# One inference step of a hybrid mLSTM and short-convolution decoder: the sample C update with its three split terms in 96 contraction rows

## What was changed

For a group of four sequences there are 32 sample tokens, so the three terms fit side by side in 96 contraction rows. For group 0 the key side `kw_sample[:, 0]` holds [high; low; high] and the value side `v_sample[:, 0]` [high; high; low]; for group 1 the keys are [low; high; high], and the values again [high; high; low]. One product of 96 rows then gives all three terms for one sequence and one half of the keys. `kw_sample` and `v_sample` are written in pieces of 32 partitions: ScalarE writes four pieces of each per head where it wrote one operation each, VectorE two each where it wrote one each. k_T no longer holds the sample columns twice. The mask per sequence is `member_of_group` (96 rows, 4 columns), and the normaliser's product becomes two (one per group) with `count_once`, which leaves out the repeated high part.

```diff
-            kwm = tile(st, "kw_masked", [2 * TS, NB // 2, DK], F32R)
+            kwm = tile(st, "kw_masked", [3 * TG, NB // 2, DK], F32R)
...
-            kws = tile(st, "kw_sample", [2 * TS, DK], F32R)
+            kws = tile(st, "kw_sample", [3 * TG, 2, DK], F32R)
...
-            vsh = tile(st, "v_sample_high", [2 * TS, DV], F32R)
-            vsl = tile(st, "v_sample_low", [TS, DV], F32R)
+            vs = tile(st, "v_sample", [3 * TG, 2, DV], F32R)
...
-            kT = tile(st, "k_T", [P, GB, T + TS])
+            kT = tile(st, "k_T", [P, GB, T])
...
-                    g.tensor_tensor(kwm[:, b % 4, :], kws[:].bitcast(F32), onehot[:, b:b + 1].bitcast(F32).to_broadcast([2 * TS, DK]),
+                    g.tensor_tensor(kwm[:, b % 4, :], kws[:, b // BG, :].bitcast(F32),
+                                    member[:, b % BG:b % BG + 1].to_broadcast([3 * TG, DK]),
                                     ALU.mult).then_inc(s_kwm, 1)
...
-                        if out.shape[2] > T:
-                            ins = a.activation(out[:, b, T:], tmp[:, b, TP:T], func,
-                                               bias=biasT[:, ds(col + GB * h + b, 1)])
...
-                        a.activation(kws[:], M[1][:, DK:2 * DK], ACT.Copy,
-                                     scale=wkcol[:, 3, ds(h, 1)]).then_inc(s_kw, 1)
+                        for i, (lead, again) in enumerate(((0, 2), (1, 2))):
+                            tok = slice(TG * i, TG * i + TG)
+                            for r in (lead, again):
+                                ins = a.activation(kws[TG * r:TG * r + TG, i, :], M[1][tok, DK:2 * DK], ACT.Copy,
+                                                   scale=wkcol[tok, 3, ds(h, 1)])
+                        ins.then_inc(s_kw, 1)
...
-                        a.activation(vsh[:], M[1][:, DV:2 * DV], ACT.Copy).then_inc(s_vt, 1)
+                        for i in range(2):
+                            for r in range(2):
+                                ins = a.activation(vs[TG * r:TG * r + TG, i, :], M[1][TG * i:TG * i + TG, DV:2 * DV],
+                                                   ACT.Copy)
+                        ins.then_inc(s_vt, 1)
...
-                        up = slice(TS, 2 * TS)
-                        v.scalar_tensor_tensor(kws[up, :], M[1][up, DK:2 * DK], wkcol[up, 3, ds(h, 1)],
-                                               kws[up, :].bitcast(F32), ALU.mult, ALU.subtract).then_inc(s_kwl, 1)
+                        for i in range(2):
+                            tok = slice(TG * i, TG * i + TG)
+                            low = slice(TG * (1 - i), TG * (1 - i) + TG)
+                            ins = v.scalar_tensor_tensor(kws[low, i, :], M[1][tok, DK:2 * DK], wkcol[tok, 3, ds(h, 1)],
+                                                         kws[tok, i, :].bitcast(F32), ALU.mult, ALU.subtract)
+                        ins.then_inc(s_kwl, 1)
...
-                        v.tensor_tensor(vsl[:], M[1][0:TS, DV:2 * DV], vsh[0:TS, :].bitcast(F32),
-                                        ALU.subtract).then_inc(s_vsl, 1)
+                        for i in range(2):
+                            tok = slice(TG * i, TG * i + TG)
+                            ins = v.tensor_tensor(vs[2 * TG:3 * TG, i, :], M[1][tok, DV:2 * DV],
+                                                  vs[tok, i, :].bitcast(F32), ALU.subtract)
+                        ins.then_inc(s_vsl, 1)
...
-                        m = 2 * nk if n == 3 else nk
                         c = (n % 2) * width + P * d
-                        ins = pe.transpose(M[n // 2][0:m, c:c + P], src[:, d, k0:k0 + m], ident[:])
+                        ins = pe.transpose(M[n // 2][0:nk, c:c + P], src[:, d, k0:k0 + nk], ident[:])
...
-                        product(M[3][0:NB, 0:DK], onehot[:], kws[:]).then_inc(s_np, 1)
+                        for i in range(2):
+                            ins = product(M[3][0:NB, 0:DK], count[:, BG * (1 - i):BG * (1 - i) + NB], kws[:, i, :],
+                                          start=i == 0, stop=i == 1)
+                        ins.then_inc(s_np, 1)
...
-                                product(out, kwm[:, b % 4, P * d:P * d + P], vsh[:], True, False)
-                                ins = product(out, kwm[0:TS, b % 4, P * d:P * d + P], vsl[:], False, True)
+                                ins = product(out, kwm[:, b % 4, P * d:P * d + P], vs[:, b // BG, :])
```

More of the change, by code:

```diff
@@ L59, in build @@
     TO = T - T0
+    BG, TG = NB // 2, TS // 2
     KB = D // P
@@ L142, in build @@
         smask = tile(heads, "sample_mask", [TS, NB, DS])
-        onehot = tile(heads, "onehot", [2 * TS, NB], F32R)
+        member = tile(heads, "member_of_group", [3 * TG, BG])
+        count = tile(heads, "count_once", [3 * TG, 3 * BG], F32R)
         fold = tile(heads, "fold", [2 * TS, TS])
@@ L163, in build @@
             fgr = tile(st, "fg_row", [H, T])
-            seqs = tile(st, "sequence_of", [2 * TS, 2, NB])
+            seqs = tile(st, "sequence_of", [3 * TG, 3, BG])
             e1r = tile(st, "e1_row", [H, T])
@@ L168, in build @@
             a1r = tile(st, "a1_row", [H, T])
-            wkr = tile(st, "wk_row", [H, T + TS])
+            wkr = tile(st, "wk_row", [H, T])
             wir = tile(st, "wint_row", [H, NB, DS])
@@ L265, in build @@
         s_gz = sem("gate_w_zeroed")
+        s_cz = sem("count_once_zeroed")
         s_ghl = sem("gate_w_split")
@@ L481, in _ @@
             const(g.affine_select(out=seqs[:], in_=seqs[:], compare_op=ALU.is_ge, fill=0.0, base=0,
-                                  pattern=[[-TS, 2], [-DS, NB]], channel_multiplier=1))
+                                  pattern=[[-TG, 3], [-DS, BG]], channel_multiplier=1))
             const(g.memset(keep[:, 0:1], 0.0))
@@ L491, in _ @@
             const(g.affine_select(out=seqs[:], in_=seqs[:], compare_op=ALU.is_ge, fill=0.0, base=DS - 1,
-                                  pattern=[[TS, 2], [DS, NB]], channel_multiplier=-1))
+                                  pattern=[[TG, 3], [DS, BG]], channel_multiplier=-1))
             const(g.tensor_tensor(fold[:], ident[:, 0:TS], ident[:, TS:2 * TS], ALU.add))
+            g.memset(count[:].bitcast(F32), 0.0).then_inc(s_cz, 1)
             pool.wait_ge(s_const, 17)
-            const(g.tensor_tensor(onehot[:], seqs[:, 0], seqs[:, 1], ALU.add))
+            pool.wait_ge(s_cz, 1)
+            const(g.tensor_tensor(count[:, BG:2 * BG], seqs[:, 0], seqs[:, 1], ALU.add))
+            const(g.tensor_tensor(member[:], seqs[:, 0], seqs[:, 1], ALU.add))
+            pool.wait_ge(s_const, 20)
+            const(g.tensor_tensor(member[:], member[:], seqs[:, 2], ALU.add))
             g.memset(pick[:], 0.0).then_inc(s_pick, 1)
@@ L511, in _ @@
             with pool.Fori(0, H) as h:
+                pool.wait_ge(s_const, 21)
                 pool.wait_ge(s_kwl, h + 1)
@@ L972, in exponents @@
                 v.tensor_scalar(wkr[:, 0:TP], arw[:, 0:TP], rows[:, TP - 1:TP], None, ALU.subtract)
[L973 to L976, removed]
+                row(v.tensor_tensor(samp(wkr), samp(arw), mx[:, :, DS - 1:DS].to_broadcast([H, NB, DS]), ALU.subtract))
             def decays():
@@ L989, in _ @@
             for n, (k0, nk) in enumerate(KT):
-                m = 2 * nk if n == 3 else nk
                 v.tensor_copy(acol[0:nk, n, :], M[0][0:nk, n * H:(n + 1) * H])
-                v.tensor_scalar(wkcol[0:m, n, :], M[0][0:m, (4 + n) * H:(5 + n) * H], DK ** -0.5, None, ALU.mult)
+                v.tensor_scalar(wkcol[0:nk, n, :], M[0][0:nk, (4 + n) * H:(5 + n) * H], DK ** -0.5, None, ALU.mult)
             v.tensor_copy(deccol[:], M[0][0:NB, 8 * H:9 * H]).then_inc(s_rowc, 1)
@@ L1339, in _ @@
                 for m, r in enumerate((arw, wkr)):
-                    m2 = 2 * nk if n == 3 and r is wkr else nk
-                    pe.transpose(M[0][0:m2, (4 * m + n) * H:(4 * m + n + 1) * H], r[:, k0:k0 + m2], ident[0:H, 0:H])
+                    pe.transpose(M[0][0:nk, (4 * m + n) * H:(4 * m + n + 1) * H], r[:, k0:k0 + nk], ident[0:H, 0:H])
             pe.transpose(M[0][0:NB, 8 * H:9 * H], decr[:], ident[0:H, 0:H]).then_inc(s_rowT, 1)
@@ L1400, in _ @@
                         by_token(kT, DV, s_vtr)
-                        pe.wait_ge(s_const, 19)
-                        product(M[3][0:NB, 0:DK], onehot[:], kws[:]).then_inc(s_np, 1)
+                        pe.wait_ge(s_const, 21)
+                        for i in range(2):
+                            ins = product(M[3][0:NB, 0:DK], count[:, BG * (1 - i):BG * (1 - i) + NB], kws[:, i, :],
+                                          start=i == 0, stop=i == 1)
+                        ins.then_inc(s_np, 1)
                     if p == 18:
```

## What the kernel has to compute

```
z = rmsnorm(x) @ w_in + b_in          # 2048 -> 11272 columns: q, k, v, gates, o, u, c, b, ga, gb
h, state = mlstm(q, k, v, ig, lf)     # 4 heads, DK = DV = 256
merged = sigmoid(ga) * (h_a @ p_a) + sigmoid(gb) * (y_b @ p_b)
x = x + merged @ w_o
x = x + relu(rmsnorm(x) @ w_up)**2 @ w_down
```

```
C_new = decay * C + einsum('bhs,bhsd,bhse->bhde', wk, k, v)    # per sequence: 8 tokens, 256 keys x 256 values
n_new = decay * n + einsum('bhs,bhsd->bhd', wk, k)
```

## Where the time went without the edit

| what | us |
|---|---|
| median of three runs | 1912.34 |
| lowest and highest run | 1911.05, 1912.5 |
| profiled execution: span from the first to the last instruction | 1911.0 |
| TensorE busy in it | 1889.9 (99%) |
| VectorE, ScalarE, GpSimd busy | 941.6, 689.5, 34.5 |
| mean granted TensorE clock | 0.997 of full speed |

### One profiled run, no edit

How to read it: one execution, slowest core, us unless ns; L and a number is a source line. 1 busy time by engine, 2 the same in 40 slices (tenths; PEclk the granted TensorE clock), 3 DMA queues, 4 the chain that set the end, 5 groups by cost and what they waited for, 6 DMA issues and landing times.

```text
span 1911.0 us, 33610 instructions
## 1 busy us (share of the span) xinstructions
PE 1889.9 (99%) x12647; PEld 1855.8 (97%) x12647; DVE 941.6 (49%) x1045; ACT 689.5 (36%) x825; POOL 34.5 (2%) x67
## 2 busy tenths in 40 slices
PE   7999999999999999999999999999999999999998
PEld 7999898989899999999999999999999999999997
DVE  6565545454454444445555544455444544455544
ACT  5344343434343333333443333333333333333331
POOL 1001000010100000000000000000000000000000
PEclk9999999999999999999999999999999999999998
DMA  7446564756465545544454444444444444444442
GB/s 208 144 127 190 132 213 133 220 119 216 138 177 146 151 143 155 152 148 148 143 172 156 140 159 145 151 150 141 160 145 151 150 147 154 143 154 151 145 155 78
DMA packets 294469, 293.86 MB, mean 154 GB/s; under 512 B 12506, under 2 KB 292314, under 8 KB 294300
## 3 DMA queue, kind: packets, MB, share of 16 engines
q1 hardware_dynamic: 283464, 282.67, 48.8%
q10 hardware_dynamic: 10692, 9.51, 1.6%
q0 software_dynamic: 272, 1.12, 0.1%
HBM read 281.10 MB, written 12.17 MB: 153 GB/s over the span
## 4 chain that ended last, share of the span: by engine, by line
PE 98%; DVE 1%; DMA 0%; issue 0%; ACT 0%; SPq 0%; DVEq 0%; ACTq 0%
PE ps L1250 97%; DVE y_out L1243 0%; PE ps L1350 0%; DMA x_tok<-in_x_sample_dram 0%; PE ps L1270 0%; DVE x_low L840 0%; DVE x_T L843 0%; PE ps L1507 0%; DVE w_low L823 0%; ACT x_high L561 0%; PE ps L1451 0%; DVE sq_acc L1216 0%; DVE x_T L1212 0%; ACT tmp L790 0%; DVEq L110 0%
## 5 line engine op out<-in xcount | busy, mean ns | idle before, releaser
L823 DVE TENSOR_TENSOR w_low<-raw,w_high 128x1024 fp32r<-128x1024 f32 x512 | 621.7, 1226 | 609.0 <-ACT w_high L543 605.1
L543 ACT ACTIVATE w_high<-raw 128x1024 fp32r<-128x1024 f32 x512 | 534.9, 1055 | 712.5 <-PE ps L1250 709.1
L1250 PE MATMUL ps<-x_high,w_high 128*128 128x320 f32 (+2 forms) x2432 | 755.5, 311 | 1.3 <-PE ps L1250 1.1
L1250 PE MATMUL ps<-x_low,w_high 128*128 128x320 f32 (+2 forms) x2432 | 755.8, 311 | 0.0
L1250 PE MATMUL ps<-x_high,w_low 128*128 128x320 f32 (+2 forms) x2432 | 753.2, 310 | 0.0
L1250 PEld LDWEIGHTS ps<-x_high,w_high 128*128 128x128 f32 x2432 | 457.5, 188 | 7.2 <-issue 4.6
L1250 PEld LDWEIGHTS ps<-x_high,w_low 128*128 128x128 f32 x2432 | 458.6, 189 | 0.0
L1250 PEld LDWEIGHTS ps<-x_low,w_high 128*128 128x128 f32 x2432 | 457.3, 188 | 0.1
L1250 PE MATMUL ps<-u_high,w_high 128*128 128x320 f32 x1024 | 316.5, 309 | 0.0
L1250 PE MATMUL ps<-u_low,w_high 128*128 128x320 f32 x1024 | 316.4, 309 | 0.0
L1250 PE MATMUL ps<-u_high,w_low 128*128 128x320 f32 x1024 | 316.4, 309 | 0.0
(11 more groups left out here) (250 smaller groups left out, 1160.2 us busy)
## 6 DMA issues: line engine op xcount, KB each, us to landing
raw<-in_w_in_dram SPq DMA_DIRECT2D x176, 512.0 KB, 3.8
raw<-in_w_up_dram SPq DMA_DIRECT2D x128, 512.0 KB, 3.9
raw<-in_w_down_dram SPq DMA_DIRECT2D x128, 512.0 KB, 3.4
raw<-in_w_o_dram SPq DMA_DIRECT2D x32, 512.0 KB, 3.5
C_state<-in_state_mlstm_C_dram SPq DMA_DIRECT2D x16, 512.0 KB, 6.5
raw<-in_state_mlstm_C_dram SPq DMA_DIRECT2D x16, 512.0 KB, 4.1
out_dram<-C_state ACTq DMA_DIRECT2D x8, 1024.0 KB, 6.8
raw<-in_p_a_dram SPq DMA_DIRECT2D x16, 512.0 KB, 4.3
```

The costliest lines, as they stand in the source:

```text
L543: a.activation(wh[:, s % RING], raw[:, s % RING], ACT.Copy).then_inc(high_done, 1)
L823: v.tensor_tensor(wl[:, s % RING], raw[:, s % RING], wh[:, s % RING].bitcast(F32), ALU.subtract).then_inc(low_done, 1)
L1250: return pe.matmul(out, lhsT, rhs, start=start, stop=stop)
```

## Timing with the edit

The kernel now needs 1.7% less time.

The changed kernel takes **1878.66 us** (median of 4 runs, 1878.37 to 1880.26) where the kernel before, timed beside it, takes 1911.69 (1910.82 to 1912.5). The ratio is 0.9826, with a 95% interval of 0.9815 to 0.9837: 33.0 us less, against 31.8 forecast; the forecast time was 1880.5. The profiled execution's own time was 1880.26, its span 1878.5.

The account below looks back on a forecast made before the run. TensorE was taken to bound the kernel (busy 1889.9 of 1911.0 us, 98% of the chain). Slots -32.4 and normaliser +0.6 gave -31.8 us, so 1912.3 became 1880.5 us; range 1877.5 to 1886.

Parts of the forecast that it names:

- The slots: TensorE's sample products between units: eight become four, 2.50 to 0.48 us a slot, 16 slots, gain 32.4 us (30.6 to 34.0).
- Ninety-six rows like eighty: At TensorE's slots: 96-row products among 128-row ones pay no change of size, as 80-row transposes do not; 0.119 us each.
- The normaliser: One more TensorE product per head, charged 0.15 us each, +0.6 us in all (ends 0.5 and 0.8).
- Turned k and v: Sixteen TensorE weight loads shrink from 128 to 64 columns: taken as 0, with 0.8 us gain as the other end.
- ScalarE and VectorE at p = 9: Extra small operations make the low part of unit 12 up to 1.9 us later, within all of p = 11: price 0.
- ScalarE and VectorE at p = 13: Extra operations delay the splits of units 17 and 18 by 1.23 us; cover 0.4 and 0.7 us: price 0.
- The waits at the slots: Slots now 4.0 us apart instead of 6.02; VectorE's state updates, masks and SyncE's queue still keep up: price 0.
- Entry and exit at a change of size: Rival: 96 rows differ from 128, so each slot pays two changes of 0.194 us; 1888.3 us, chance 0.07.
- each product alone: Rival: each 96-row product's weights are not loaded under the one before, 0.313 us each; about 1894 us, chance 0.03.
- the slower one: Rival: 96-row products drain TensorE and cost 0.96 us each, like the 16-row float32 product; 1937 us, chance 0.02.
- The late pieces: Rival: 32-partition operations put 2.5 us ahead of unit 17, so TensorE waits 0.9 us per head; 1884 us, chance 0.05.
- That the change does nothing: Rival: TensorE waits at each slot for the state updates as long as the products took; about 1912 us, chance 0.01.

Follow-up runs that it names:

- the run with 128 rows: Changed kernel with its packed 96-row products put on 128 rows, the last 32 zero on both sides: 1879.08 us, ratio 0.9829.
- three runs: Kernel before, low products on 128 rows: 1886.52 us; kernel before, low products reordered two by two: 1899.0 us; changed kernel, 64 of 96 rows multiplied: 1885.07 us.
- prompt C: Changed kernel with the 16-row float32 products of the prompt's C update on 128 rows, the rest zero: 1875.74 us, ratio 0.9809.
- the doubled pieces: Changed kernel with ScalarE's four 32-partition pieces at p = 13 issued once more into a tile nothing reads: 1884.19 us, ratio 0.9854.
- the slot with 64 rows: Changed kernel with only the first 64 of the 96 rows multiplied, one split term left out: 1885.07 us, ratio 0.9859.

## Review

### Why the prediction was right

*What bounds it* held: TensorE's chain lost what its queue lost, and no wait took the place.

*The slots* held: 2.04 us a slot by the chain against 2.02, 32.6 against 32.4. The step within the slot was 0.118 against 0.119 taken. Where rows of this trace had the same size (the query products), the price was right to the hundredth. The 109 ns of the Trainium skill (TensorE: Matmul & The Clock Gate, Back-to-back issue gap), an estimate quoted beside it, would have given 33.0; the measured step of 0.118 decides against it.

*Ninety-six rows like eighty* held, and is shown by the run with 128 rows. The price per change was taken as 0.194 and came out as 0.20 in the times of three runs (0.200, 0.205 and 0.200), as 0.194, 0.190 and 0.199 in their chains, and as 0.19 in prompt C.

*The normaliser* was mis-sized: charged at 0.6 us, it cost 0.08 to 0.10 per head by the chain, 0.4 in all. By TensorE's timeline of the kernel after, the two products take 0.32 where one took 0.20, 0.12 more:

```profile
195.60 0.48 PE L1266 MATMUL ps<-kw_sample,count_once 96*8 96x256 f32 x2
195.92 0.28 PE L1266 MATMUL ps<-w_high,q_masked 128*128 128x256 f32 x1
```

So the second product cost no more than a step of 0.119, the lower end of the term, and 0.15 was too much.

*Turned k and v* held: the chain's piece of eight transposes is 0.87 us before and after, 0 as taken. *ScalarE and VectorE at p = 9* held too: the piece behind the turned k, with the units that come after, takes 14.01 us before and 13.99 after, so nothing there waited for the pieces of k.

*ScalarE and VectorE at p = 13* had the right mechanism and a wrong size. Three more pieces were charged 0.27 each, the step between a wide operation and the next; a piece takes 0.385, so four take 1.54 where 1.08 stood in the sum. The cover was about 0.26 us instead of 0.4. The price stayed 0 because the error was smaller than the cover, which the prediction could not know: in this term it was lucky, and the doubled pieces show how little would have turned it.

*The waits at the slots* held, with VectorE's two state updates of the first slot done about 221.21 and the next slot at 222.76. The timeline of VectorE in the kernel after, as in the earlier trace rows:

```profile
219.81 1.40 DVE L1100 SCALAR_TENSOR_TENSOR C_state<-C_state,rows_bc,ps 128x512 f32<-128x512 f32 x2
```

*The rivals.* Entry and exit at a change of size, each product alone, and the slower one with an odd size as dear as a 16-row product, all fell with the first slot's timeline: no product of it, nor the first one behind it, starts more than 0.15 us after the one before. The last of these was also priced from the wrong cause: the 16-row product of the earlier trace rows is dear by its two passes and by its changes, and 128 rows take the changes away, as prompt C shows. The late pieces fell by about 0.26 us. That the change does nothing fell with the ratio.

*The sum* was 31.8 and the measurement 33.0; the interval of the ratio allows 31 to 35. The chain's own 32.3 lies 0.5 above the sum: about 0.2 from the slots and 0.2 from the normaliser. What is left, 0.7, is less than the runs of one kernel differ by.

### What to carry to other kernels

Look in the timeline for products with 64 contraction rows or fewer among products with more: in these runs each change between 128 rows and so few cost 0.19 to 0.20 us of TensorE's time where the products had 208 columns or more, which is more than a product of 256 columns itself (0.119). In an attention sum, whose products of few rows have 16 and 64 columns, it was 0.15 on average. Where TensorE is the path, pack the terms into one product of over 64 rows (68, 80 and 96 rows paid no change here), or fill the rows with zeros, which cost nothing here; where neither can be, put products of a size next to each other. Before small operations are added on another engine, compare their length with the time between the end of what is queued behind them and its use, since an engine that is busy for a third of the span can be a quarter of a microsecond from the path at one place.

### What was not expected of the hardware

- Adding rows of zeros makes the kernel faster: the low product with twice the rows took 25.6 us off the kernel before, and all few-row products filled up took 9.2 off the kernel after.
- The price of a change stands in no single record. At the slot with 64 rows it is spread over three steps (0.09, 0.19 and 0.11 us for two changes), and the unit's first product behind the slot is shown with 0.42 us where the others have 0.31. Only steps between starts, added up over a whole slot, give 0.2 us.
- ScalarE's copy of 32 partitions from PSUM is no shorter than one of 128: each of the four pieces is about 0.37 us long for 256 columns, where the wide one is 0.36. So splitting the operation by partitions multiplied its cost. The pieces also follow each other more slowly, at 0.385, than the four copies into `v_tok` ahead of them (two of 128 partitions, one of 16, one of 64), which take 1.07 us from 195.88 to 196.95, 0.27 each. The number of partitions can't be the reason for that; what is, no run here shows.
